# Sums over the partitions in a DeltaNet/attention head, taken as two products of rounded halves instead of one float32 product

## The edit

Each operand of such a sum is now made in two float32r halves, the rounded value and the rounded rest, and summed by two products that accumulate, with a rounded matrix of ones. ScalarE squares each tile twice (once in float32, once rounded), and VectorE subtracts. For the decay, VectorE splits the gate column and makes four operand tiles instead of two. The new tiles lie over buffers that are idle then.

```diff
@@ ScalarE, before the heads
+            nc.scalar.activation(ones_r[:], ones, ACT.Copy).then_inc(ones_made.sem, 1)
@@ ScalarE, head
                 nc.scalar.activation(sqa, at(mixedf, h), ACT.Square).then_inc(sq_done.sem, 1)
+                nc.scalar.activation(sq_high[2], at(mixedf, h), ACT.Square).then_inc(sq_high_made.sem, 1)
...
                         nc.scalar.activation(tmp[:, part, :], act3[:, part, :], ACT.Square).then_inc(sq_done.sem, 1)
+                        nc.scalar.activation(sq_high[part], act3[:, part, :], ACT.Square).then_inc(sq_high_made.sem, 1)
...
                 nc.scalar.activation(tmp[:, 0, :], pd[4], ACT.Square).then_inc(onorm.sem, 1)
+                nc.scalar.activation(o_high, pd[4], ACT.Square).then_inc(o_high_made.sem, 1)
@@ VectorE, head
                 dve.wait_ge(*gcur_made.after(h))
+                V.tensor_copy(g_split[:, 0], gcur[:, 1]).then_inc(g_split_made.sem, 1)
+                dve.wait_ge(*g_split_made.after(h, 1))
+                V.tensor_tensor(g_split[:, 1], gcur[:, 1], g_split[:, 0].bitcast(F32), ALU.subtract).then_inc(g_split_made.sem, 1)
+                dve.wait_ge(*g_split_made.after(h))
                 for d in range(2):
-                    V.tensor_tensor(CL[:, d], cst[...], gcur[:, 1, :, d]..., ALU.mult).then_inc(gu_made.sem, 1)
+                    upto = cst[...]
+                    for i, to in enumerate((CLr, Tr)):
+                        V.tensor_tensor(to[:, d]..., upto, g_split[:, i, :, d]..., ALU.mult).then_inc(gu_made.sem, 1)
+
+                def square_low(i):
+                    full = (tmp[:, 0, :], tmp[:, 1, :], sqa)[i]
+                    dve.wait_ge(*sq_high_made.after(h, (2, 3, 1)[i]))
+                    V.tensor_tensor(sq_low[i], full, sq_high[i].bitcast(F32), ALU.subtract).then_inc(sq_low_made.sem, 1)
+
                 for part, tile in enumerate((8, 0, 16)):
                     ...
                     if part == 0:
                         s(0)
+                    if part == 1:
+                        square_low(2)
                 if out:
                     low_halves(0)
+                square_low(0)
                 s(1)
+                square_low(1)
                 ada_columns(4 + h)
...
                     ada_next(12 + c)
+                dve.wait_ge(*o_high_made.after(h))
+                V.tensor_tensor(o_low, tmp[:, 0, :], o_high.bitcast(F32), ALU.subtract).then_inc(o_low_made.sem, 1)
@@ TensorE, head
                 pe.wait_ge(*gu_made.after(h))
                 for d in range(2):
-                    M(pd[d], ones, one(CL[:, d]), start=True, stop=True).then_inc(gc_sum.sem, 1)
+                    M(pd[d], ones_r[:], CLr[:, d], start=True, stop=False)
+                    M(pd[d], ones_r[:], Tr[:, d], start=False, stop=True).then_inc(gc_sum.sem, 1)
                 run(8, 14)
-                pe.wait_ge(*sq_done.after(h, 2))
-                M(pd[3], ones, tmp[:, 0, :], start=True, stop=True).then_inc(ss_sum.sem, 1)
+                pe.wait_ge(*sq_low_made.after(h, 2))
+                M(pd[3], ones_r[:], sq_high[0], start=True, stop=False)
+                M(pd[3], ones_r[:], sq_low[0], start=False, stop=True).then_inc(ss_sum.sem, 1)
                 pe.wait_ge(*ada_out.after(4 + h))
-                pe.wait_ge(*sq_done.after(h, 3))
-                M(pd[5], ones, tmp[:, 1, :], start=True, stop=True).then_inc(ss_sum.sem, 1)
+                pe.wait_ge(*sq_low_made.after(h, 3))
+                M(pd[5], ones_r[:], sq_high[1], start=True, stop=False)
+                M(pd[5], ones_r[:], sq_low[1], start=False, stop=True).then_inc(ss_sum.sem, 1)
...
-                pe.wait_ge(*sq_done.after(h, 1))
-                M(pd[2], ones, sqa, start=True, stop=True).then_inc(ss_sum.sem, 1)
+                pe.wait_ge(*sq_low_made.after(h, 1))
+                M(pd[2], ones_r[:], sq_high[2], start=True, stop=False)
+                M(pd[2], ones_r[:], sq_low[2], start=False, stop=True).then_inc(ss_sum.sem, 1)
                 run(14, 20)
...
-                pe.wait_ge(*onorm.after(h, 1))
-                M(pd[2], ones, tmp[:, 0, :], start=True, stop=True).then_inc(sso_sum.sem, 1)
+                pe.wait_ge(*o_low_made.after(h))
+                M(pd[2], ones_r[:], o_high, start=True, stop=False)
+                M(pd[2], ones_r[:], o_low, start=False, stop=True).then_inc(sso_sum.sem, 1)
```

More of the change, by code:

```diff
@@ L51 @@
 LEVELS = 7
+UNDER_SPLITS = 2 * KV_HEADS * S + 2 * HEADS * S + 3 * ADA_W + LEVELS * P // 2 + 3 * (S + 2) + 3 * S + 2 * S + 2 * S + 4 * S
 C_N = C_PAR + 2 * LEVELS
@@ L170, in build @@
         gcur = sb("gcur", [P, 4, NB, 2], F32, mixer)
+        g_split = sb("g_split", [P, 2, NB, 2], F32R, mixer)
+        ones_r = sb("ones_r", [P, P], F32R, mixer)
         glast = sb("glast", [P, 2, NB], F32, mixer)
@@ L174, in build @@
         mixer.close()
+        split_in = ExitStack()
+        sb("under_splits", [P, UNDER_SPLITS], F32, split_in)
+        CLr = sb("CLr", [P, 2, S], F32R, split_in)
+        Tr = sb("Tr", [P, 2, S], F32R, split_in)
+        PTr = sb("PTr", [P, 4, S], F32R, split_in)
+        XTr = sb("XTr", [P, S], F32R, split_in)
+        sb("under_qr", [P, S], F32, split_in)
+        qrr = sb("qrr", [P, S], F32R, split_in)
+        split_in.close()
         two = lambda t: t.rearrange("p d b n -> p (d b n)")
@@ L229, in build @@
         pd23 = pdt[:, 2:4, :].rearrange("p a n -> p (a n)")
+        sq_high = [PTr[:, i] for i in (0, 1, 2)]
+        sq_low = [XTr[:], qrr[:], PTr[:, 3]]
+        o_high, o_low = sq_high[0], sq_high[1]
         blocks = lambda t: t.rearrange("p (b n) -> p b n", n=P)
@@ L276, in build @@
         gcur_made = signal("gcur_made")
-        gu_made = signal("gu_made", 2)
+        ones_made = signal("ones_made")
+        g_split_made = signal("g_split_made", 2)
+        gu_made = signal("gu_made", 4)
+        sq_high_made, sq_low_made = signal("sq_high_made", 3), signal("sq_low_made", 3)
+        o_high_made, o_low_made = signal("o_high_made"), signal("o_low_made")
         gap_masked = signal("gap_masked")
@@ L513, in evacuate @@
                 nc.scalar.activation(dst, pw[t % 2][:], ACT.Copy).then_inc(tile_taken.sem, 1)
+            act.wait_ge(consts_in, 16)
             act.wait_ge(*c_sum.after(0))
+            nc.scalar.activation(ones_r[:], ones, ACT.Copy).then_inc(ones_made.sem, 1)
             nc.scalar.activation(cond[:], pd[3][:, 0:KT], ACT.Silu).then_inc(cond_made.sem, 1)
@@ L1004, in head @@
                 dve.wait_ge(*gcur_made.after(h))
+                V.tensor_copy(g_split[:, 0], gcur[:, 1]).then_inc(g_split_made.sem, 1)
+                dve.wait_ge(*g_split_made.after(h, 1))
+                V.tensor_tensor(g_split[:, 1], gcur[:, 1], g_split[:, 0].bitcast(F32), ALU.subtract).then_inc(g_split_made.sem, 1)
+                dve.wait_ge(*g_split_made.after(h))
                 for d in range(2):
-                    V.tensor_tensor(CL[:, d], cst[:, C_CUM + d * P:C_CUM + (d + 1) * P].unsqueeze(1).broadcast_to([P, NB, P]),
-                                    gcur[:, 1, :, d].unsqueeze(2).broadcast_to([P, NB, P]), ALU.mult).then_inc(gu_made.sem, 1)
+                    upto = cst[:, C_CUM + d * P:C_CUM + (d + 1) * P].unsqueeze(1).broadcast_to([P, NB, P])
+                    for i, to in enumerate((CLr, Tr)):
+                        V.tensor_tensor(to[:, d].rearrange("p (b n) -> p b n", n=P), upto,
+                                        g_split[:, i, :, d].bitcast(F32).unsqueeze(2).broadcast_to([P, NB, P]), ALU.mult) \
+                            .then_inc(gu_made.sem, 1)
+                def square_low(i):
+                    full = (tmp[:, 0, :], tmp[:, 1, :], sqa)[i]
+                    dve.wait_ge(*sq_high_made.after(h, (2, 3, 1)[i]))
+                    V.tensor_tensor(sq_low[i], full, sq_high[i].bitcast(F32), ALU.subtract).then_inc(sq_low_made.sem, 1)
                 for part, tile in enumerate((8, 0, 16)):
```

## The computation

```python
def l2_normalize(x, eps=NORM_EPS):
    return x * lax.rsqrt(jnp.sum(x * x, axis=-1, keepdims=True) + eps)
...
q = (rms_norm(q) * q_gain)                     # attention queries, per head
...
q = l2_normalize(q.reshape(B, S, DN_HEADS, DN_KEY_DIM)) * DN_KEY_DIM ** -0.5
k = l2_normalize(k.reshape(B, S, DN_HEADS, DN_KEY_DIM))
...
gc = jnp.cumsum(g.reshape(B, H, N, C), axis=-1)   # log decay
...
o = rms_norm(o) * norm_w * gate
```

## Baseline

| | before |
|---|---|
| time, median of 3 | 2723.61 us (2722.92 to 2724.69) |
| profiled execution: time, span | 2723.72 us, 2720.8 us |
| busy PE / DVE / ACT / POOL | 2576.9 / 1431.9 / 1018.0 / 189.4 us |
| one middle head (761.78 to 863.50): length; PE, DVE, ACT busy | 101.72; 101.55, 68.08, 43.61 us |
| granted clock in that head | 1.00 |
| records of one float32 128x512 sum over partitions | 2, each 590 ns |
| copy of a head's 32 gate columns on DVE (L1001) | 0.18 us |
| longest waits of PE inside the heads | 8.1 (act_lo L985) and 2.8 (CL L1006), once each |

### Profiler output for the unedited kernel

The page is one execution under the profiler, slowest core; times in us unless marked ns, Lnnn a source line. Parts: engine busy times, 40 slices in busy tenths (PEclk is TensorE's granted clock), DMA queues, the critical chain, the costliest instruction groups (busy, mean ns, idle before and its releaser), DMA issues.

```text
span 2720.8 us, 35447 instructions
## 1 busy us (share of the span) xinstructions
PE 2576.9 (95%) x12198; PEld 2096.4 (77%) x12198; DVE 1431.9 (53%) x1846; ACT 1018.0 (37%) x1422; POOL 189.4 (7%) x270
## 2 busy tenths in 40 slices
PE   2589999999999989988999999999999999999997
PEld 2467888888888868776888888887888888888885
DVE  5835666666666653446444444444344444444454
ACT  4124344344344343334443234442234432223334
POOL 2200211211211201100000000000000000000000
PEclk9689999999999989999999999999999999999998
DMA  9935445444444422432333333333333323333233
GB/s 339 307 98 161 139 117 148 139 118 145 139 120 142 139 62 63 132 93 62 97 96 90 92 104 93 100 91 90 105 93 97 96 87 95 103 98 95 86 91 124
DMA packets 436095, 318.42 MB, mean 117 GB/s; under 512 B 12582, under 2 KB 408657, under 8 KB 435537
## 3 DMA queue, kind: packets, MB, share of 16 engines
q1 hardware_dynamic: 406192, 212.19, 27.3%
q0 software_dynamic: 28928, 104.87, 12.1%
q10 hardware_dynamic: 929, 0.74, 0.1%
HBM read 313.56 MB, written 4.19 MB: 117 GB/s over the span
## 4 chain that ended last, share of the span: by engine, by line
PE 89%; DVE 4%; DMA 3%; issue 2%; ACT 1%; ACTq 0%; DVEq 0%
PE pw L1307 23%; PE pw L1309 23%; PE pw L1308 23%; PE pw L1291 2%; PE pw L1293 2%; PE pw L1292 2%; PE pd L1523 2%; PE pd L1546 1%; PE pd L1559 1%; DMA T<-in_w_ada_dram 1%; PE pd L1506 1%; PE pd L1566 1%; DMA DD<-in_w_ada_dram 1%; DVE ada_acc L864 1%; DVE PTb L864 1%
## 5 line engine op out<-in xcount | busy, mean ns | idle before, releaser
L1307 PE MATMUL pw<-act_hi,w_hi 128*128 128x512 f32 x2048 | 825.8, 403 | 12.9 <-DVE act_lo L1202 9.2
L848 DVE TENSOR_TENSOR w_lo<-raw,w_hi 128x1024 fp32r<-128x1024 f32 x426 | 520.6, 1222 | 548.9 <-ACT w_hi L502 546.4
L1309 PE MATMUL pw<-act_hi,w_lo 128*128 128x512 f32 x2048 | 800.4, 391 | 0.0
L1308 PE MATMUL pw<-act_lo,w_hi 128*128 128x512 f32 x2048 | 798.7, 390 | 0.0
L502 ACT ACTIVATE w_hi<-raw 128x1024 fp32r<-128x1024 f32 x426 | 450.2, 1057 | 518.9 <-PE pw L1309 433.2
L1307 PEld LDWEIGHTS pw<-act_hi,w_hi 128*128 128x128 f32 x2048 | 385.6, 188 | 108.0 <-issue 23.3
L1309 PEld LDWEIGHTS pw<-act_hi,w_lo 128*128 128x128 f32 x2048 | 385.2, 188 | 82.8
L1308 PEld LDWEIGHTS pw<-act_lo,w_hi 128*128 128x128 f32 x2048 | 385.9, 188 | 81.9 <-issue 7.2
L1307 PE MATMUL pw<-mh_hi,w_hi 128*128 128x512 f32 x704 | 280.4, 398 | 1.1 <-DVE w_lo L848 1.1
L1308 PE MATMUL pw<-mh_lo,w_hi 128*128 128x512 f32 x704 | 278.3, 395 | 0.0
L1309 PE MATMUL pw<-mh_hi,w_lo 128*128 128x512 f32 x704 | 278.3, 395 | 0.0
(11 more groups left out here) (264 smaller groups left out, 2555.3 us busy)
## 6 DMA issues: line engine op xcount, KB each, us to landing
raw<-in_w_up_dram SPq DMA_DIRECT2D x176, 512.0 KB, 4.1
ada_w<-in_w_ada_dram POOLq DMA_DIRECT2D x128, 512.0 KB, 4.3
raw<-in_w_in_dram SPq DMA_DIRECT2D x88, 512.0 KB, 3.8
raw<-in_w_down_dram SPq DMA_DIRECT2D x64, 384.0 KB, 3.5
raw<-in_w_down_dram SPq DMA_DIRECT2D x64, 320.0 KB, 3.2
raw<-in_w_out_dram SPq DMA_DIRECT2D x32, 512.0 KB, 4.4
DD<-in_w_ada_dram POOLq DMA_DIRECT2D x16, 512.0 KB, 5.5
EG<-in_w_ada_dram POOLq DMA_DIRECT2D x16, 512.0 KB, 5.2
```

The costliest lines, as they stand in the source:

```text
L848: V.tensor_tensor(w_lo[slot][:], raw[slot][:], w_hi[slot][:].bitcast(F32), ALU.subtract).then_inc(lo_made.sem, 1)
L1307: M(bank, w_hi[slot][:, k, :], hi[:, k0 + k, :], start=first, stop=False)
L1308: M(bank, w_hi[slot][:, k, :], lo[:, k0 + k, :], start=False, stop=False)
L1309: ins = M(bank, w_lo[slot][:, k, :], hi[:, k0 + k, :], start=False, stop=last)
```

## On the chip

The edit cost 0.56% of the run time.

| | before | after |
|---|---|---|
| time, median of four | 2724.15 us | 2740.44 us (2735.64 to 2741.31) |
| ratio, 95% interval | | 1.0056 (1.0038 to 1.0073): slower |
| profiled execution: time, span | 2723.72, 2720.8 us | 2735.64, 2733.7 us |
| output norm of the first head to that of the seventh, a sixth | 101.69 us | 104.38 us |

The profiled execution after is the shortest of its four. The page's first lines: TensorE's busy time fell by 11.5 us (2576.9 before), and the span grew by 12.9 us.

A forecast was written before the change was run, and what follows sets the result against it. It took TensorE to set the pace in middle heads, VectorE and ScalarE mattering only where it waits. Six middle heads lose 11 us, the first gains about 2: +9 us; the clock adds 5: 2737 us, range 2722 to 2751.

The forecast's parts named there:

- The saving on TensorE: In each head's six sums: two float32r products replace one float32, about 0.4 us saved a sum, 2.4 us a head.
- The waits: At a middle head's first two norm sums: TensorE waits 3.0 and 1.3 us for VectorE, net loss about 1.8 us.
- The clock: In middle heads: a 3 us wait may lower TensorE's granted clock, 2 us each in half of them, +5 us.
- The ends: First and last head: the first, whose VectorE starts early, gains about 2 us; the last stays near even.
- the strongest other way: At the sums: VectorE makes the low squares before TensorE needs them, no waits, 2705 us; chance of faster 0.12.

## Review

### Why the prediction was right

- **Main cause.** The kernel got slower, 2724.15 to 2740.44 us, because the halves put work into VectorE's program ahead of the sums, in a chain that left no room for it. From one head's output norm to the first level of the inverse T in the next head (T is the triangular inverse of the DeltaNet part), VectorE's chain took 31.72 us and TensorE's own work 32.15 us; with the change the chain took 33.65 us, and TensorE got to T after 34.07 us. What follows in a head took 69.5 to 69.6 us in both, so a middle head grew by the same 1.9 us. In such a head TensorE saved about 2.7 us on six sums and lost about 4.6 us in four new waits, three on VectorE and one on ScalarE's copy of the projection's last tile out of PSUM; a lower clock added 1.5 us in three of six heads. With the decay alone in halves the kernel took 2732.56 us; with the norms alone 2721.14 us, level with the 2722.32 us of the kernel before beside it. So the decay's part on VectorE (two small operations and two products of 0.6 us, which delay everything behind them) is the larger cause, and the squares' low halves cost only on top of it.
- **The saving on TensorE** was forecast as 0.4 us a sum, from starts 0.85 us apart for float32 and 0.23 us for float32r. It held: two rounded products start 0.23 us apart, and the six sums of a head got 2.7 us shorter, 0.45 us each, with what it costs to change between the two kinds. The Trainium skill (FP8 and Floating Point Precision, TensorE Precision Notes) states that true float32 takes four passes through the array; the 0.85 us, 3.7 times the 0.23 us, agrees.
- **The waits** were forecast as 4.3 us a middle head, for the low halves of the first two norm sums, a net loss of 1.8 us; the net loss was 1.9 us where the clock did not add to it. The VectorE times behind it were met within 0.2 us: counted from the output norm, the low half for the first norm sum was forecast at 15.9 us and ended at 15.8 us, that for the second at 17.7 and 17.5 us. Only the places of the waits were off. I had put 3.0 us before the first norm sum and 1.3 us before the second. Two waits that I had not seen came earlier, 0.42 us for ScalarE's copy of the last tile (the output norm's sum, now shorter, no longer covers it) and 0.76 us for the weight split that stands behind the decay's operations, so 1.21 and 1.16 us were left for the sums. The total held in spite of that because VectorE's program sets when the sums can run: what TensorE waits earlier it does not wait later. The second wait ended with the modulation columns, an operation of 0.16 us right behind the low half in VectorE's program.
- **The clock** was forecast as 2 us in half of the middle heads, after a wait of 3 us. In the profiled execution no wait in these heads was longer than 1.21 us; so that the sum of 5 us was nearly met, with 4.5 us, is luck in part. The granted clock fell to 0.5 in five of six, and three of them were longer for it, by 1.5 us each; in the other two the slow stretch took up time in which TensorE would have waited. That execution took 2735.64 us and the median one 2740.44 us; the same 1.5 us in the other three heads would nearly fill that gap, but only one execution was traced, so this stays open.
- **The ends.** The first head gained 1.2 us (forecast 2), the last lost 0.4 us (forecast even). In the two traces the program behind the heads, where nothing was changed, took 2.5 us less after; one execution of each says no more about that.
- **The step that failed** is the strongest other way, that with VectorE in time the whole saving would stand, at 2705 us. It took VectorE to matter only at the sums. With the low halves left out, and VectorE's work with them, the kernel took 2719.36 us, only 3 us less than the kernel before, and its middle heads were no shorter (101.69 us): TensorE then waited 1.2 us a head for T. Before, VectorE had finished T 0.43 us ahead of TensorE, so most of the 2.4 us saved on TensorE had nowhere to go; and the little that the chain could have gained went to two VectorE products that GpSimd's now lengthened, by 1.34 us together. With one of these two (a step of the adaLN modulation's sums, 1.28 us alone and 2.02 us there) moved out of that chain as well, the same kernel took 2710.78 us.
- **Filling the wait did not remove it.** With two k-steps of other work put into the wait ahead of the norm sums, the changed kernel took 2734.89 us, and the wait came back as 1.0 us at T. With the same adaLN product of VectorE moved behind T as well it took 2725.04 us.

### What to carry to other kernels

Where one engine shows no idle time, another may still be a fraction of a microsecond behind it: before pricing a saving on the busy engine, follow the next engine's chain between the points where the two meet, and read how long before it is needed each result is ready. Work moved to the engine with half its time free is not free when it stands in a chain ahead of the busy one; here 1.6 us of VectorE operations a head, for the decay alone, made the kernel 10 us slower, though the change took about 0.8 us a head off TensorE. If a wait is filled and comes back further on with the same engine behind it, that engine's chain is the bound, and only a shorter chain (or an operation moved out of it) helps.

### What the runs showed of the hardware

- The granted clock fell without a long idle stretch. In one middle head TensorE's waits before the fall were 0.42, 0.76, 1.21 and 1.16 us, with products between them, and then it ran 3.4 us at 1.2 GHz (starts 0.43 us apart in place of 0.23 us). In two others it fell with no more than the waits of 0.42 and 0.76 us before it, and in one it did not fall at all, with the same four waits. With two k-steps put ahead of the norm sums and an adaLN product moved behind T, it fell in five of the six after waits of no more than 0.42 and 0.77 us; there it cost nothing that shows (102.4 to 102.6 us, against 102.54 us in the sixth, which waited 1.15 us at the sums instead). The Trainium skill (TensorE: Matmul & The Clock Gate, Part 1: The HAM clock gate) states two levels only, half rate and full; the rows agree: 0.50 from 679 to 681 us, 1.00 in the stretches without such a fall.
- VectorE and GpSimd hold each other up. A VectorE product of two operands in SBUF took 2.02 us in place of 1.28 us when GpSimd's mask product had begun 0.22 us earlier, and GpSimd's took 1.80 us in place of 1.16 us when VectorE's had begun first. The Trainium skill (SBUF — State Buffer, SBUF: two separate sides) states that the two engines share a port pair, which a VectorE instruction with two inputs in SBUF needs against a GpSimd one that reads SBUF, and that the one that starts first holds it for its whole instruction; both orders in these traces agree. A VectorE product with one input in PSUM (the `XT` product of the kernel before), begun 0.42 us into GpSimd's, took 0.69 us, as did the like product just ahead of it (783.91 us) that no GpSimd product overlapped. So TensorE's being early made VectorE slower, by which engine came first.
